# Grouping an expert stage by four dots, and transposing tokens before their norm, in a decoder block

## The edit

The expert stage: each step's dots go through polynomial, tanh and coefficients in four groups of four. POOL now issues one `up` gather and one `down` gather in turn from the start, with `down` seven slots ahead; before, `down` ran up to 21 slots ahead of `up`. The `down` ring has four buffers for the first 32 slots, as the other four lie where `w_out` is, and eight behind them. The work of tile 1 between attention and experts (`mergedT`, `w_out`) and the queries are spread between the matmuls of steps 0 and 1, the queries in thirds. In the last step DVE adds one slot's row itself, where it added six.

The front: PE transposes the tokens as they arrive, unnormed; DVE scales them by the norm's weight, and only the copy for the later products is scaled by the token's own factor, while the first product's result is scaled on its way out of PSUM. The norm weights are loaded as 16 rows by ACT's queue and transposed on PE, instead of element by element by POOL's queue; `pos_k` and `pos_v` are loaded as rows and transposed on PE, too.

```diff
...
@@ -49,11 +49,13 @@
 STEPS = 2 * NH
 LAST = STEPS - 1
 DIAGS = SLOTS
-LAG = 5
-ADDED = (1, 3, 5, 7, 9, 11)
+FOUR = 4
+LEAD = 6
+EARLY = 2 * SLOTS
+ADDED = (11,)
 HALVED = (13, 14, 15)
 WEIGHED = [k for k in range(SLOTS) if k not in ADDED + HALVED]
-TAIL = STEPS * SLOTS - SLOTS - LAG
+WEIGHED_OR_HALVED = [k for k in range(SLOTS) if k not in ADDED]
...
+def dn_place(n):
+
+    if n < EARLY:
+        return n % FOUR, n // FOUR + 1
+    slot, turn = n % RING, (n - EARLY) // RING + 1
+    return slot, turn + (EARLY // FOUR if slot < FOUR else 0)
+
+
+def dn_before(n):
+
+    if n < EARLY:
+        return n - FOUR if n >= FOUR else None
+    if n < EARLY + RING:
+        return EARLY - FOUR + n % RING if n % RING < FOUR else None
+    return n - RING
...
+        cmpw_sb = sb("cmpw", 320)
+        cmpw, pos_nat = view(cmpw_sb, 0, 5, 64), view(cmpw_sb, 0, 2, P)[0:16]
         ring_dn = [gates[:, 0:1024], gates[:, 1024:2048], dn_spare[:, :], view(pool_bd, 5376, 1024)]
-        ring_dn += [view(region_w, 1024 * r, 1024) for r in range(4)]
-        ring_up = view(region_w, 4096, RING, 1024)
+        ring_dn += [view(region_w, 8192 + 1024 * r, 1024) for r in range(4)]
...
         xn1 = gt[:, 1, 0:DM]
+        raw = [gt[:, t, 0:DM].rearrange("p (k n) -> p k n", k=KC) for t in range(2)]
...
-                gather(ring_dn[k % RING], dn_in[k % RING], a["expert_down"], k, s)
+                slot, before = dn_place(n)[0], dn_before(n)
+                if before is not None:
+                    pool.wait_ge(dn_used, before + 1)
+                else:
+                    if slot >= FOUR:
+                        pool.wait_ge(wo_half, 1)
+                gather(ring_dn[slot], dn_in[slot], a["expert_down"], k, s)
             def up(n):
                 s, k = n // SLOTS, n % SLOTS
-                low, slot, turn = up_place(n)
-                if n >= TAIL + 2 * RING:
-                    pool.wait_ge(up_used, n - 2 * RING + 1)
-                elif low:
-                    pool.wait_ge(dn_used, (STEPS - 1) * SLOTS + RING + slot + 1)
-                elif n >= TAIL:
-                    pool.wait_ge(up_used, TAIL - RING + (n - TAIL) // 2 + 1)
-                elif n >= RING:
+                if n >= RING:
                     pool.wait_ge(up_used, n - RING + 1)
+                elif n in (0, FOUR):
+                    pool.wait_ge(y_mm, 6 + 2 * (n // FOUR))
                 gather(up_row(n), up_landed(n)[0], a["expert_up"], k, s)
-            for n in range(13):
-                if n == RING // 2:
-                    pool.wait_ge(y_mm, 6)
+            for n in range(LEAD + 1):
                 down(n)
-            pool.wait_ge(y_mm, 8)
-            for n in range(4):
-                up(n)
-                down(13 + n)
-            for n in range(17, 20):
-                down(n)
-            pool.wait_ge(wo_half, 1)
-            for n in range(4, RING):
-                up(n)
-                down(16 + n)
-            done = 16 + RING
-            for n in range(RING, STEPS * SLOTS):
-                if n == SLOTS:
+            for n in range(STEPS * SLOTS):
+                if n == 4 * SLOTS:
                     rstd_h(1)
                 if n == 10 * SLOTS:
                     pool.wait_ge(ssq3, 1)
                     rstd(stat[:, 26:27], stat[:, 24:25], DM).then_inc(rstd3, 1)
                 up(n)
-                for _ in range(2):
-                    if done <= n + SLOTS + LAG and done < STEPS * SLOTS:
-                        down(done)
-                        done += 1
+                if n + LEAD + 1 < STEPS * SLOTS:
+                    down(n + LEAD + 1)
             pool.wait_ge(ssq3, 3)
             own.link(pool.tensor_tensor(out=stat[:, 27:28], in0=stat[:, 28:29], in1=stat[:, 29:30], op=ALU.add))
             pool.tensor_tensor(out=stat[:, 27:28], in0=stat[:, 27:28], in1=stat[:, 63:64], op=ALU.pow).then_inc(rstd3, 1)
...
+            for n, name in enumerate(("norm1_g", "norm2_g")):
+                act.dma_start(g_nat[n * KC:(n + 1) * KC, :], a[name].rearrange("o (k p) -> (o k) p", p=P)).then_inc(gain_in, 16)
...
-            for t in range(2):
-                act.wait_ge(rstd1, t + 1)
-                copy(gt[:, t, 512:DM], xs[:, t, 512:DM], stat[:, 2 + t:3 + t]).then_inc(xn_act, 1)
...
             for v, name in enumerate(("pos_k", "pos_v")):
-                for half in range(2):
-                    act.dma_start(pos_row[half * HD:(half + 1) * HD, v, :],
-                                   a[name].rearrange("(l h) d -> h d l", h=2)[half], allow_slow_non_contiguous=True).then_inc(pos_in, 16)
+                act.dma_start(pos_nat[:, v, :], a[name].rearrange("(l h) d -> l (h d)", h=2)).then_inc(posv_in, 16)
             def a_unit(u, dst, cols=None, scale=1.0):
                 act.wait_ge(a_mm, u + 1)
                 w = cols or dst.shape[-1]
                 return copy(dst, banks[6 + u % 2][:, 0:w], scale)
             for t in range(2):
-                a_unit(t, mla_tok[:, t, :]).then_inc(a_cp, 1)
+                act.wait_ge(rstd1, t + 1)
+                a_unit(t, mla_tok[:, t, :], scale=stat[:, 2 + t:3 + t]).then_inc(a_cp, 1)
...
-            def gelu_tanh(s):
-                act.wait_ge(poly_ready, s + 1)
-                act.activation(gel[:, 1, :], gel[:, 0, :], ACT.Tanh, scale=per_token(GELU_S1, tile_of(s))).then_inc(tanh_ready, 1)
+            def gelu_tanh(s, q):
+                act.wait_ge(poly_ready, FOUR * s + q + 1)
+                act.activation(gel[:, 1, four(q)], gel[:, 0, four(q)], ACT.Tanh, scale=per_token(GELU_S1, tile_of(s))).then_inc(tanh_ready, 1)
             def diagonal(k, s):
-                if k == 0:
-                    act.wait_ge(cof_ready, s + 1)
+                act.wait_ge(cof_ready, FOUR * s + k // FOUR + 1)
                 if s > 0:
                     act.wait_ge(up_used, (s - 1) * SLOTS + k + 1)
                 act.activation(diag[:, k, :], ident[:, :], ACT.Copy, scale=of_slot(cof, s, k)).then_inc(diag_ready, 1)
...
-            for k in WEIGHED:
-                diagonal(k, LAST)
-            for nth, k in enumerate(HALVED):
...
+            for q in range(FOUR):
+                gelu_tanh(LAST, q)
+                for k in range(FOUR * q, FOUR * q + FOUR):
+                    if k not in ADDED:
+                        diagonal(k, LAST)
             act.wait_ge(half_used, 1)
...
+            def rawT_copy(t, half):
                 dve.wait_ge(xt_mm, 2 * t + half + 1)
-                dve.tensor_tensor(out=xTv[:, 4 * half:4 * half + 4, tok_rows[t]],
+                dve.tensor_tensor(out=raw[t][:, 4 * half:4 * half + 4, :],
                                   in0=banks[xt_bank(t, half)][:, :].rearrange("p (a b) -> p a b", a=4),
-                                  in1=bc(g1c[:, 4 * half:4 * half + 1], [[1, 4], [0, P]]), op=ALU.mult).then_inc(xt_cp, 1)
-
...
+            def normedT(t, half):
+
+                dve.wait_ge(rt_mm, t + 1)
+                dve.wait_ge(xr_cp, 2 * t + half + 1)
+                dve.tensor_tensor(out=xTv[:, 4 * half:4 * half + 4, tok_rows[t]], in0=raw[t][:, 4 * half:4 * half + 4, :],
+                                  in1=bc(banks[4 + t][:, 0:1], [[0, 4], [1, P]]), op=ALU.mult).then_inc(xt_cp, 1)
+
...
@@ -1340,8 +1349,8 @@
                                          op0=ALU.mult, op1=ALU.add).then_inc(chosen_ready, 1)
                 yield
-            AHEAD = 7
-            OWN_TURN = 27
+            AHEAD = 12
+            OWN_TURN = 32
...
@@ -1350,23 +1359,40 @@
                                            scalar2=per_token(HALF, t), op0=ALU.mult, op1=ALU.mult))
             def dot(k, s):
-                dve.wait_ge(dn_in[k % RING], (2 * s + k // RING + 1) * 16)
-                row = ring_dn[k % RING]
+                if isinstance(s, int):
+                    slot, count = dn_place(s * SLOTS + k)
+                else:
+                    slot, count = k % RING, 2 * s + k // RING + 1 + (FOUR if k % RING < FOUR else -FOUR)
+                dve.wait_ge(dn_in[slot], count * 16)
+                row = ring_dn[slot]
                 dve.tensor_tensor_reduce(out=row, in0=xn_ps[:, :], in1=row, scale=1.0, scalar=0.0,
                                          op0=ALU.mult, op1=ALU.add, accum_out=hdn[:, k:k + 1]).then_inc(dn_used, 1)
-            def polynomial(s, t):
-
-                dve.wait_ge(dn_used, (s + 1) * SLOTS)
-                link(dve.tensor_copy(dots, hdn))
-                link(dve.scalar_tensor_tensor(out=gel[:, 0, :], in0=dots, scalar=per_token(GELU_C2, t), in1=dots, op0=ALU.mult, op1=ALU.mult))
-                dve.scalar_tensor_tensor(out=gel[:, 0, :], in0=gel[:, 0, :], scalar=1.0, in1=dots, op0=ALU.add, op1=ALU.mult).then_inc(poly_ready, 1)
-
-            def coefficients(s):
-
-                dve.wait_ge(tanh_ready, s + 1)
-                link(dve.scalar_tensor_tensor(out=gel[:, 2, :], in0=gel[:, 1, :], scalar=1.0, in1=dots, op0=ALU.add, op1=ALU.mult))
```

(247 more changed lines are left out.)

172 lines of the change are left out of this document (51 added, 121 removed).

## The computation

```python
D_MODEL, SEQ, PEER_HEADS, PEER_TOPK = 1024, 256, 8, 16       # 16384 experts
...
xn = rms_norm(h, norm1_g[layer])
(nsa_q, k_cmp, ..., gate_nsa, gate_mla) = _split_columns(xn @ w_in[layer], IN_SPLITS)
...
h = h + merged @ w_out[layer]
h = h + peer_ffn(rms_norm(h, norm2_g[layer]), peer_w_query[layer], ...)

def peer_ffn(x, w_query, sub_keys_1, sub_keys_2, expert_down, expert_up):
    q = (x @ w_query)...                       # a query for each token and head
    v1, i1 = lax.top_k(s1, K)
    v2, i2 = lax.top_k(s2, K)
    ...
    top_s, top_pos = lax.top_k(cand_s, K)      # 16 experts for each token and head
    g = jax.nn.softmax(top_s, axis=-1)
    ...
    u = expert_down[e]
    hdn = jax.nn.gelu(jnp.einsum('chkd,cd->chk', u, xt))
    return jnp.einsum('chk,chkd->cd', g * hdn, expert_up[e])
```

## The kernel as it stood

| | |
|---|---|
| median of 3 runs | 966.86 us |
| lowest and highest | 959.04 and 968.86 us |
| the profiled execution, its time | 974.51 us |
| its span | 972.7 us |
| TensorE clock granted, mean | 0.927 |
| PE, DVE, ACT, POOL busy | 79%, 57%, 18%, 60% of the span |
| DMA over the span | 308.96 MB, 318 GB/s mean |
| the gathers' queue | 268.48 MB, 73.3% of 16 engines' span |

### One profiled run, no edit

One profiled execution on the slowest core, in us unless ns is written; L12 is line 12 of the kernel. 1 busy time (PEld: TensorE's weight loads), 2 busy tenths in 40 slices (PEclk: granted clock), 3 DMA queues, 4 the chain that ended last, 5 costly groups with the idle time before them and its releaser, 6 DMA issues.

```text
span 972.7 us, 9232 instructions
## 1 busy us (share of the span) xinstructions
PE 771.9 (79%) x2510; PEld 419.3 (43%) x2510; DVE 559.1 (57%) x1476; ACT 174.2 (18%) x534; POOL 585.5 (60%) x720
## 2 busy tenths in 40 slices
PE   7999999999796677775797785869873949767785
PEld 5988778465442333332343332434322424222232
DVE  2456564178895655654556665666555655654433
ACT  2232433010320202021202030202120201101001
POOL 7875431046677565654666666767676666767663
PEclk9999999999899797977898998889997979999998
DMA  9945612849999899987999999999999999999995
GB/s 277 223 147 207 236 68 88 344 161 362 382 338 398 311 376 334 369 324 262 343 371 362 366 353 411 321 377 372 353 366 376 329 370 352 372 343 401 358 411 192
DMA packets 103732, 308.96 MB, mean 318 GB/s; under 512 B 22672, under 2 KB 27536, under 8 KB 103696
## 3 DMA queue, kind: packets, MB, share of 16 engines
q0 software_dynamic: 73792, 268.48, 73.3%
q1 hardware_dynamic: 24768, 39.91, 12.1%
q10 hardware_dynamic: 5136, 0.15, 0.4%
HBM read 306.93 MB, written 1.05 MB: 317 GB/s over the span
## 4 chain that ended last, share of the span: by engine, by line
PE 45%; another core or an unknown queue 24%; POOL 12%; issue 8%; DMA 6%; ACT 2%; ACTq 1%; DVE 1%; POOLq 0%; SPq 0%; DVEq 0%
PE bank L1499 40%; POOL region_w L627 9%; DMA region_w<-in_expert_up,chosen 4%; PE xn_ps L1499 3%; PE bank L1502 2%; ACT pool_bd L873 1%; POOL gates L627 1%; ACTq L711 1%; POOL dn_spare L627 1%; POOL pool_bd L627 1%; DMA gates<-in_expert_up,chosen 1%; DMA pool_bd<-in_expert_down,chosen 1%; DMA x_sb<-in_x 0%; ACT pool_bd L693 0%
## 5 line engine op out<-in xcount | busy, mean ns | idle before, releaser
L1499 PE MATMUL bank<-region_w,pool_bd 128*128 128x512 f32 (+2 forms) x1004 | 478.1, 622 | 60.8 <-DMA region_w<-in_expert_up,chosen 44.2
L627 POOL DMA_INDIRECT region_w<-in_expert_up,chosen x250 | 238.0, 952 | 182.2 <-issue 69.0
L1499 PEld LDWEIGHTS bank<-region_w,pool_bd 128*128 128x128 f32 x1004 | 194.2, 202 | 316.0 <-issue 291.2
L1355 DVE CUSTOM_DVE_ANT_0 region_w<-xn_ps,region_w 128x1024 f32<-128x1024 f32 x128 | 156.6, 1224 | 158.6 <-DMA region_w<-in_expert_down,chosen 114.1
L627 POOL DMA_INDIRECT region_w<-in_expert_down,chosen x128 | 121.9, 953 | 39.3 <-issue 35.1
L873 ACT ACTIVATE pool_bd<-ident,pool_bd 128x128 f32<-128x128 f32 x250 | 83.7, 392 | 217.3 <-PE bank L1499 115.5
L1355 DVE CUSTOM_DVE_ANT_0 gates<-xn_ps,gates 128x1024 f32<-128x1024 f32 x64 | 78.1, 1223 | 36.9 <-DMA gates<-in_expert_down,chosen 33.2
L1502 PE MATMUL bank<-ident,pool_bd 128*128 128x128 f32 x30 | 9.3, 408 | 111.3 <-ACT pool_bd L693 98.5
L693 ACT ACTIVATE pool_bd<-bank 128x256 f32<-128x256 f32 (+3 forms) x49 | 19.0, 388 | 332.0 <-remote 275.3
L627 POOL DMA_INDIRECT gates<-in_expert_down,chosen x64 | 62.1, 970 | 23.5 <-issue 18.3
L1502 PEld LDWEIGHTS bank<-ident,pool_bd 128*128 128x128 f32 x30 | 4.1, 186 | 122.7 <-ACT pool_bd L693 106.7
(11 more groups left out here) (283 smaller groups left out, 821.7 us busy)
## 6 DMA issues: line engine op xcount, KB each, us to landing
region_q<-in_w_in SPq DMA_DIRECT2D x4, 2048.0 KB, 8.6
region_q<-in_w_query SPq DMA_DIRECT2D x1, 6144.0 KB, 22.6
region_w<-in_expert_up,chosen POOLq DMA_INDIRECT x250
region_w<-in_w_out SPq DMA_DIRECT2D x1, 3072.0 KB, 20.8
x_sb<-in_x SPq DMA_DIRECT2D x4, 512.0 KB, 4.0
region_q<-in_w_in SPq DMA_DIRECT2D x2, 1024.0 KB, 11.3
region_q<-in_w_in SPq DMA_DIRECT2D x16, 128.0 KB, 3.1
region_w<-in_wb_nsa SPq DMA_DIRECT2D x1, 2048.0 KB, 13.8
```

What stands on the lines that cost most here:

```text
L627: pool.indirect_dma_start(out=row, out_offset=None, in_=table, in_offset=bass.IndirectOffsetOnAxis(ap=of_slot(chosen, s, k), axis=0)).then ...
L1355: dve.tensor_tensor_reduce(out=row, in0=xn_ps[:, :], in1=row, scale=1.0, scalar=0.0, op0=ALU.mult, op1=ALU.add, accum_out=hdn[:, k:k + 1]) ...
L1499: return pe.matmul(out_, lhsT, rhs, start=start, stop=stop)
```

## Timing with the edit

Slower: a run takes 3.0% more time than it did.

The kernel with the change takes 994.11 us (median; 991.29 to 1000.09), the one before 967.53 us (959.04 to 974.62): 1.0297 times as long, 95% interval 1.0259 to 1.0335. It is 3.0% slower.

What follows compares the result with a forecast made beforehand. The prediction took the gathers to bound the kernel behind the front. From 967 us it took off 24 us for better fed gathers and 3 us for the front, giving 940 us, range 922 to 964.

Steps and rivals of the forecast that it cites:

- What bounds the kernel: Behind the front, the gathers bound the kernel; their queue is busy for 73.3% of 972.7 us, 713 us for 268.48 MB.
- The step that failed: Expert stage, ends of steps: groups of four release first coefficients twelve dots earlier, so up buffers empty as they fill.
- the term: Expert stage: a better fed gather queue saves up to 47 us, of which half, about 24 us, was expected.
- The rival: Expert stage: ACT, held behind a diagonal's buffer, delays each tanh; 43 us shows, near 1007 us; slower by over 1%: 0.11.
- The start: First two expert steps: only four down buffers and w_out between matmuls, given as a reason to expect only half.
- The front: Before the expert stage: pos loads stop holding ACT's queue 9.41 us and PE's first product comes earlier, saving 3 us.
- The chance of 0.11 for slower: Whole kernel: slower by over 1% had 0.11, within 1% 0.13, faster by over 1% 0.76.

## Afterwards

### Why the prediction was wrong

The main cause of the 3.0%: in the changed kernel the dots on DVE, which free the `down` buffers, stand in program order behind results of ACT and PE, four times a step for a tanh and once for the key scores. ACT in turn copies a query right ahead of a tanh, and waits there for PE. A DVE that stands some 10 us stops POOL's gathers, as at most eight `down` rows can be fetched ahead of it. Making the queries four slots earlier, with no work changed, took the kernel from 994.11 to 973.51 us, and POOL's wait for dots in the 600 us of the steady stage from 62.3 to 5.6 us. That run moved the query copies and the key scores together; their shares are open.

- *What bounds the kernel.* The prediction said: the gathers, at a rate set by how well their queue is fed. That held. The lost time is lost bytes per second (from 300 to 900 us 347 GB/s, where the kernel before had 356 and, with the front of the change alone, 359), and where the order was mended the rate went to 363.
- *The step that failed.* The prediction said that the supply breaks off at the ends of steps because all 16 dots must be done before the one tanh, and that groups of four with a lead of seven slots let coefficients be ready before the `up` rows land. Neither held. At the step's end that it read, POOL went on at 419.57 us and the tanh began only at 420.71 us, so POOL can't have stood for it; PE, which frees the `up` buffers, had stood 13.52 us for ACT's copy of a query. Over the whole stage before, PE stood 2.2 us for diagonals, the last form of the coefficients, 98.5 us for query copies and 44.2 us for `up` rows. After, it stood 124.0 us for diagonals and 14.1 us for `up` rows: the coefficients became the late ones. POOL's wait for PE did fall, from 62.5 to 17.2 us, but its wait for dots rose to 82.0 us in the two largest groups.
- *Why the results came late.* The prediction counted the seven slots for the `up` side only. They also say where DVE is when PE is at a given slot. Counted in the code, from the slot behind which PE makes a result to the dot at which DVE needs it, less the slots that `down` runs ahead of `up` (21 at most before, seven after):

| | before | after | queries four slots earlier |
|---|---|---|---|
| a query, whose copy stands ahead of a tanh on ACT | 26 − 21 = 5 | 4 − 7 = −3 | 8 − 7 = 1 |
| key scores, for the next choice | 29 − 21 = 8 | 7 − 7 = 0 | 11 − 7 = 4 |

The change asks for queries three steps ahead instead of four, begins the choice five slots sooner and puts a query copy in the middle of a step's tanhs. What ran out is this distance, and the run with earlier queries gave four slots of it back. By the same count a longer lead alone would make DVE ask sooner still; no run changed the lead, so that isn't shown.

- *The size of the gain.* Half of 47 us, 24 us, was the term. The steady stage may hold a gain, hidden by the order: with the queries earlier it moved 363 GB/s, against 356 in the kernel before and 359 in the one with the front alone, 4 to 7 GB/s × 600 us = 2.4 to 4.2 MB, about 7 to 12 us. So even with the order right the term was at least twice too large.
- *The rival.* Slower, near 1007 us, through ACT held in order so that each tanh is late: right in kind, and 13 us off. The holder was wrong, so the nearness is in part luck. It was not a diagonal waiting for its buffer (ahead of diagonals ACT stood 113.7 us for coefficients, 3.9 us for PE and 12.6 us for something unnamed), but the copy of a query waiting for PE, and the wait for key scores beside it. DVE's idle time ahead of the coefficients was 99.2 us, where the rival had 43 us showing.
- *The start.* The prediction named the four buffers and `w_out` of the first two steps, and gave them no price. From 200 to 300 us the change lost 5.5 MB, about 15 us. With also the first two steps' queries moved earlier, some 6 us of it came back in the windows. Two trials that freed the other four buffers early made POOL stand 14.92 and 16.05 us for `w_out` and were no faster. What the rest of the start is due to is open.
- *The front.* 3 us were expected. The front of the change alone, put on the old kernel, ran at 0.9958 of its time (0.9913 to 1.0003), and the first expert gather came 1.4 us sooner. The direction fits; the size can't be told from nothing.

The chance of 0.11 for slower was too low. The view of waits before the change had DVE waiting for rows (114.1 us in one group) and little else; the question to ask was what, besides the rows, a dot would be behind once the order changed, and how early that was.

### What to carry to other kernels

When a loop is split into finer groups, list for each in-order engine what each new wait depends on, through every engine on the way. Count the slots from where each result is made to where it is needed, and take off the slots that the one that needs it runs ahead of the one that makes it: here the rest fell from 5 and 8 slots to −3 and 0. If a profile shows the engine that frees buffers waiting for another engine's result instead of for data, move the producer of that result before touching work: here four slots on PE were worth 20.6 us. A wait that gets shorter on one ring (`up`) is won only if it doesn't come back on the other (`down`) that the same queue serves. And before a break is put down to an operation, check that the operation ended before the break did.

### What the hardware showed that I had not expected

Results of PE reach the engine that waits for them many microseconds after PE's last matmul for it, in the expert stage. It was so before the change already; the timeline of before, around the end of a step:

```profile
403.66 0.81 PE L1499 MATMUL bank<-region_q,oT 128*128 x3
...
404.31 1.88 PE L1499 MATMUL bank<-region_w,pool_bd 128*128 128x512 f32 x4
...
419.27 0.38 ACT L693 ACTIVATE pool_bd<-bank 128x256 f32<-128x256 f32 x1 [22.03 <-remote]
...
419.71 0.69 PE L1502 MATMUL bank<-ident,pool_bd 128*128 128x128 f32 x2 [13.52 <-ACT pool_bd L693]
...
420.71 0.30 ACT L866 ACTIVATE pool_bd<-pool_bd,stat 128x16 f32<-128x16 f32 x1
```

The query's last matmul ends at 404.47, the next work of PE at 406.19, and PE then stands 13.52 us for ACT's copy of that query (L693), while ACT waits for PE until 419.27. The step's tanh (L866) comes behind it. After the change the same gaps were 506.65 to 512.94, and 527.50 to 534.50 for key scores. The trace names the releaser only "remote". Whatever waits for PE goes on at nearly the same time: POOL, standing for an `up` buffer, at 419.57, 513.00 and 534.00. The Trainium skill, "Perfetto Trace Analysis", section "Tensor Engine Instruction (MATMUL, LD_WEIGHTS)", says that the recorded end of a matmul is an estimate, and that the semaphore update follows only when PSUM has acknowledged the data; the trace agrees that the waiting engine goes on later than the recorded end, but no page or run here says why by 6 to 15 us. All this happened with the DMA engines full (407 GB/s from 404 to 420 us before; 408 from 505 to 515 and 405 from 526 to 536 us after); whether that is the cause was not tried and is open. It matters because a copy that looks early on PE's timeline is late for ACT.
